# Loading half tiles of expert rows in one transfer instead of two, in the down stage of a PEER layer

## The diff under test

In the down stage, `load_whole` loads the 4 KB that a half tile has on each partition with one transfer of 512 KB. It waits for the splits of both quarters of the half tile that it overwrites and signals one semaphore, `raw_in[s][0]`. The first two half tiles are still loaded by quarters, as in the stages before. `split_down` takes the place of `split_hi` in the down stage: it waits for the whole half tile and then rounds one quarter, as before. VectorE's splits and the products are unchanged.

```diff
     def experts_sync(sp):
+        def load_whole(c, s, src):
+            sp.wait_ge(hi_done, 2 * c + 2)
+            sp.wait_ge(lo_done, 2 * c + 2)
+            sp.dma_start(raw[:, s].rearrange("p a b -> p (a b)"), src).then_inc(raw_in[s][0], 16)
+
...
         for s in range(RAW):
-            load_half(sp, C0 + s, s, expert_v[0, s])
+            if s < 2:
+                load_half(sp, C0 + s, s, expert_v[0, s])
+            else:
+                load_whole(C0 + s, s, expert_v[0, s])
...
                 for s in range(RAW):
-                    load_half(sp, C0 + 4 * i + s, s, expert_v[0, 4 * i + s])
-        load_half(sp, C0 + RAW, 0, expert_v[0, RAW])
+                    load_whole(C0 + 4 * i + s, s, expert_v[0, 4 * i + s])
+        load_whole(C0 + RAW, 0, expert_v[0, RAW])
...
         with sp.Fori(0, NK // 4) as i:
             for s in range(RAW):
-                load_half(sp, C0 + NK + 4 * i + s, s, expert_v[1, 4 * i + s])
+                load_whole(C0 + NK + 4 * i + s, s, expert_v[1, 4 * i + s])
...
-        halves(act, w_part, split_hi, between, after_pass)
+
+        def split_down(act, q0, k):
+            act.wait_ge(raw_in[k // 2 % RAW][0], 2 * q0 + 16 * (k // (2 * RAW)) + 16)
+            act.wait_ge(mm_done, q0 + k + 1)
+            nc.scalar.copy(hi[k % SPLIT][:], raw_quarter(k)).then_inc(hi_done, 1)
+        act.wait_ge(raw_in[1][1], 4 * C0 + 16)
+        halves(act, w_part, split_down, between, after_pass)
```

More of the change, by code:

```diff
@@ L1687, in stream @@
                 for s in range(RAW):
-                    load_half(sp, C0 + 4 * i + s, s, expert_v[0, 4 * i + s])
-        load_half(sp, C0 + RAW, 0, expert_v[0, RAW])
+                    load_whole(C0 + 4 * i + s, s, expert_v[0, 4 * i + s])
+        load_whole(C0 + RAW, 0, expert_v[0, RAW])
         spill(PAIR_U - 1, 1)
         for s in range(1, RAW):
-            load_half(sp, C0 + RAW + s, s, expert_v[0, RAW + s])
+            load_whole(C0 + RAW + s, s, expert_v[0, RAW + s])
         sp.wait_ge(w_mul, UP_CHUNKS + 4)
@@ L1701, in experts_sync @@
                     for s in range(RAW):
-                        load_half(sp, C0 + 8 * i + 4 * h + 4 + s, s, expert_v[0, 8 * i + 4 * h + 4 + s])
+                        load_whole(C0 + 8 * i + 4 * h + 4 + s, s, expert_v[0, 8 * i + 4 * h + 4 + s])
                         if first == 1 and h == 1 and s == 0:
```

## What the kernel has to compute

```python
act = jax.nn.gelu(jnp.einsum('cd,chkd->chk', hc, expert_u[idx]))
return jnp.einsum('chk,chkd->cd', gate * act, expert_v[idx])
```

## Where the time went without the edit

| | |
|---|---|
| time, median of 3 runs | 2220.94 us (2220.33 to 2221.99) |
| the profiled execution | 2219.33 us, span 2217.6 us, granted clock 0.993 |
| TensorE busy | 2187.3 us, 99% of the span |
| VectorE, ScalarE, GpSimd busy | 75%, 55%, 31% |
| chain that ended last | PE 74%, of which L2167 18% and L2171 10% (down stage) |
| transfers of `expert_v` tiles | 512 of 256 KB |

### One profiled run, no edit

How to read it: one execution, slowest core, us unless ns; L and a number is a source line. 1 busy time by engine, 2 the same in 40 slices (tenths; PEclk the granted TensorE clock), 3 DMA queues, 4 the chain that set the end, 5 groups by cost and what they waited for, 6 DMA issues and landing times.

```text
span 2217.6 us, 55792 instructions
## 1 busy us (share of the span) xinstructions
PE 2187.3 (99%) x16578; PEld 2141.8 (97%) x16578; DVE 1664.2 (75%) x3039; ACT 1215.7 (55%) x2217; POOL 680.1 (31%) x516
## 2 busy tenths in 40 slices
PE   9999999999999999999999999999999999999997
PEld 8999899999999999999999999999999999999997
DVE  8678778887766667888886444476778887888886
ACT  6445366667455444555555444454565655665664
POOL 0221100002011000688888888400624222111120
PEclk9999999999999999999999999999999999999998
DMA  7887766666556556787777888698889998888884
GB/s 239 281 292 237 247 188 209 196 215 224 182 191 205 170 167 183 187 182 182 189 180 178 199 184 183 164 335 276 242 277 330 329 322 294 285 287 295 300 282 170
DMA packets 337993, 514.36 MB, mean 232 GB/s; under 512 B 87276, under 2 KB 126564, under 8 KB 337772
## 3 DMA queue, kind: packets, MB, share of 16 engines
q1 hardware_dynamic: 263244, 427.59, 60.9%
q0 software_dynamic: 58016, 71.54, 12.8%
q10 hardware_dynamic: 16640, 14.16, 2.0%
HBM read 487.87 MB, written 25.24 MB: 231 GB/s over the span
## 4 chain that ended last, share of the span: by engine, by line
PE 74%; DVE 1%; DMA 0%; ACT 0%; issue 0%; DVEq 0%; SPq 0%; ACTq 0%
PE ps L2167 18%; PE ps L314 15%; PE ps L317 15%; PE ps L313 15%; PE ps L2171 10%; PE ps L2191 0%; DMA raw<-weights 0%; PE ps L1394 0%; ACT hi L296 0%; DVE lo L301 0%; DVE x L2148 0%; PE ps L2200 0%; DVE yc L1432 0%; DVE fin_r L374 0%; DVE x L2089 0%
## 5 line engine op out<-in xcount | busy, mean ns | idle before, releaser
L301 DVE TENSOR_TENSOR lo<-raw,hi 128x512 fp32r<-128x512 f32 x1504 | 1026.7, 694 | 462.3 <-ACT hi L296 436.7
L296 ACT CAST hi<-raw 128x512 fp32r<-128x512 f32 x1504 | 924.8, 620 | 720.6 <-PE ps L317 441.7
L313 PE MATMUL ps<-h_hi,hi 128*128 128x264 f32 (+1 forms) x3200 | 822.5, 286 | 1.0 <-DVE h_lo L950 1.0
L314 PE MATMUL ps<-h_lo,hi 128*128 128x264 f32 (+1 forms) x3200 | 821.0, 286 | 0.0
L313 PEld LDWEIGHTS ps<-h_hi,hi 128*128 128x128 f32 x3200 | 602.4, 188 | 7.8 <-issue 5.9
L314 PEld LDWEIGHTS ps<-h_lo,hi 128*128 128x128 f32 x3200 | 602.7, 188 | 0.3 <-issue 0.2
L317 PE MATMUL ps<-h_hi,lo 128*128 128x264 f32 (+1 forms) x3200 | 523.9, 285 | 6.6 <-DVE lo L301 6.6
L1726 POOL DMA_INDIRECT w_spill<-chosen,widx x256 | 440.2, 1719 | 266.6 <-DVE widx L1949 188.8
L2167 PE MATMUL ps<-whl,hi 128*128 128x432 f32 x2048 | 491.3, 362 | 1.7 <-ACT half_sum L1810 1.1
L317 PEld LDWEIGHTS ps<-h_hi,lo 128*128 128x128 f32 x3200 | 444.9, 188 | 8.7 <-DVE lo L301 8.7
L2167 PEld LDWEIGHTS ps<-whl,hi 128*128 128x128 f32 x2048 | 350.1, 191 | 10.4 <-issue 1.2
(11 more groups left out here) (302 smaller groups left out, 1726.0 us busy)
## 6 DMA issues: line engine op xcount, KB each, us to landing
raw<-u_tiles SPq DMA_DIRECT2D x512, 256.0 KB, 3.1
raw<-expert_v SPq DMA_DIRECT2D x512, 256.0 KB, 6.1
raw<-weights SPq DMA_DIRECT2D x480, 256.0 KB, 3.2
w_spill<-zeros ACTq DMA_DIRECT2D x16, 864.0 KB, 6.2
wld<-w_spill SPq DMA_DIRECT2D x32, 432.0 KB, 4.4
qb<-q_spill POOLq DMA_DIRECT2D x8, 512.0 KB, 6.2
w_spill<-chosen,widx POOLq DMA_INDIRECT x256
u_spill<-ust SPq DMA_DIRECT2D x128, 24.0 KB
```

The lines of the kernel that those rows point to most:

```text
L296: nc.scalar.copy(hi[k % SPLIT][:], raw_quarter(k)).then_inc(hi_done, 1)
L301: nc.vector.tensor_tensor(lo[k % SPLIT][:], raw_quarter(k), hi[k % SPLIT][:].bitcast(F32), ALU.subtract).then_inc(lo_done, 1)
L313: pe.matmul(out, a, rhs[0][:, first + j, 0:n], start=start and j == 0, stop=False)
L314: pe.matmul(out, a, rhs[1][:, first + j, 0:n], start=False, stop=False)
```

## Measured

Slower: a run takes 1.4% more time than it did.

The changed kernel takes 2253.05 us (median of 6 runs, 2250.37 to 2255.41) against 2221.47 us for the kernel before in the same session: a ratio of 1.0141, with a 95% interval from 1.0128 to 1.0154. It is slower by about 31 us, outside the range of the forecast. The span of the profiled execution went from 2217.6 to 2252.5 us.

A forecast was written before the change was run, and what follows sets the result against it. TensorE was taken to bound the down stage, with the changed loads only moving slack: 0 us on the path, perhaps 1 us at the start of the stage, so 2221.5 us expected, 2214 to 2230.

The forecast's parts named there:

- What bounds the stage: Down stage: TensorE sets the pace, 1.20 us a quarter; quicker transfers could give back at most about 4 us, 0.2%.
- The landing: Down stage: time for a transfer of 512 KB to land, estimated between 6.2 and 7.3 us.
- The time in the slot: Down stage: refill comes 0.62 + 0.69 us after the later split starts, leaving 7.1 us for landing, 8.3 before.
- The ring of splits as a cover: Down stage: the ring of 4 splits catches what the slack lacks, 3.0 us more before TensorE stops.
- The way to the other side: Down stage: VectorE's additions delay splits; some 10 of 256 half tiles stop TensorE about 1 us each, 2231 us; slower 0.18.

## Review

### Why the prediction was wrong

The forecast was 2221.5 us (2214 to 2230) and no change; the kernel took 2253.05 us, 1.0141 of the kernel before (1.0128 to 1.0154).

**The main cause.** With whole half tiles a slot of the ring of 4 is in use from the issue of its transfer until both quarters are split (rounded by ScalarE, the difference taken by VectorE), and between the two quarters ScalarE and VectorE do other work: a split of `W` (0.61 us on VectorE) and the addition of a gathered row (1.28 us). In one turn of the first pass that loop took 11.33 us (7.28 us for the transfer, 3.74 us for the splits, 0.3 us for issue and waits) and 10.8 us on the average of 230 us, while TensorE is through with the 4 half tiles of the ring in about 9.8 us. With those two operations moved to between two half tiles, and nothing else changed, the splits of a half tile took 2.55 us where they are shown and the kernel 2219.54 us, a ratio of 1.0000 (0.9985 to 1.0014) to the kernel before. The same move in the kernel before gave 0.9991 (0.9970 to 1.0013), so that the order has no gain of its own in which a loss could hide. The addition is the larger part: cut to an eighth of its columns it left 1.0046 (1.0018 to 1.0075), all of the gain in the first pass. That the place of this work is the cause is shown; through which end of the loop it acts is not, since the move also spread the refills, which then landed after 6.3 and 6.8 us instead of 7.2 and 7.1 (medians).

**What bounds the stage: right, but too narrow.** It was said that TensorE sets the pace and that ScalarE hardly waits for rows of experts (2.4 us). That holds for the kernel before, but says nothing about how far a loop is from taking the pace over. The longer of its two loops was about 9.1 us against 9.8 us.

**The landing: right.** 512 KB was put between 6.2 and 7.3 us. The chain of waits of the changed kernel goes through 14 transfers from 1640 to 1870 us: 9 of them took 7.1 to 7.3 us, the others 4.74 to 8.19 us. The Trainium skill, "DMA: Bandwidth & Descriptors", section "Anatomy of one DMA — SWDGE (gpsimd) path", gives a fit of 2.0 us plus the bytes by 436 GB/s, for transfers issued by GpSimd; worked out from it, an estimate for 512 KB is 3.2 us. The rows, of transfers that SyncE issues, show more than twice that with the DMA engines 0.86 busy, and the rows decide.

**The time in the slot: the step that failed.** The slack, the time that a transfer may take, was reckoned as 7 quarters of 1.20 us less 0.62 + 0.69 us for two splits, 7.1 us. This has only the splits between a landing and the refill: 1.20 + 1.31 = 2.51 us. The trace of the kernel before already showed the two other operations between the quarters of one half tile (at 1642.44 and 1642.97 us, the `lo` of the second quarter not before 1644.17), and they made it 3.74 us; the 0.3 us for issue and waits was left out too. In the kernel before, a quarter's buffer was given back by itself, so that only the second quarter bore them. With the two operations moved away the splits took 2.55 us, near the 2.51 us reckoned, and the kernel took 2219.54 us, near the 2221.5 us forecast.

**The ring of splits as a cover: wrong for a loop.** What was missing was to be caught by 3.0 us that the ring of 4 splits gives before TensorE stops. Such a ring covers a delay that comes once: with the two operations moved, ScalarE still waited 42.0 us for transfers in 230 us of the first pass, and TensorE did 1481 matmuls for 1496. A loop of 11.3 us falls 1.5 us behind in each turn of 9.8 us, and by this estimate the 3.0 us are used up after two turns; the changed kernel did 1367 matmuls in the 230 us. In the second pass the loss is small, 1537 matmuls for 1565, where in the kernel before the DMA engines were less busy as well (0.88 for 0.94). There the same work lies between the quarters, but the transfers landed sooner, after 6.2 and 6.6 us (medians).

**The way to the other side: named, but priced too low.** Additions that hold splits back while gathers share the DMA engines were given 10 stops of 1 us among 256 half tiles. That the additions hold the splits back is most of what the runs show; what the gathers' share of the DMA engines adds was not isolated. It was taken for an accident of a few half tiles, but the addition comes in a fixed place of the program: 96 of them, all but one between the two quarters of half tiles of the same two slots of the ring.

**What the runs rule out.** The size of the transfer is not the cause: 512 KB transfers with the other work moved cost nothing (1.0000), and with both waits of the change and two transfers of 256 KB the kernel took 2272.42 us, 1.0235 (1.0218 to 1.0252), more than with one of 512 KB. The Trainium skill says on the same page, section "Bandwidth", that transfers are to be batched to 1 MiB or more. No run here has 1 MiB; at equal waits the larger transfer was the faster one, 1.0141 with 512 KB for 1.0235 with 256 KB, but whether the size is the reason was not isolated. A larger transfer ties up a slot until its last quarter is split, and that is what cost the time here. Nor is it one wait alone: the later issue alone, in two transfers of 256 KB, cost 0.39% (0.23 to 0.55), the later start of the splits alone 0.62% (0.45 to 0.79).

### What to carry to other kernels

When a transfer is made larger, work out the whole loop of a buffer: landing, everything that the readers do in their order until the last read ends, and the issue; compare it with the time in which the bottleneck goes once round the ring. A ring of results behind it covers single delays and not a loop that is too long. Look in the timeline for work of other streams between the first and the last read of one buffer: done in order on the same engine, it counts as part of the loop. Moving it to between two buffers cost nothing here (0.9991 in the kernel before), and it spread the refills as well.

### What was not expected of the hardware

Twice the bytes in one transfer landed only about 1 us later in the same stretch of the first pass: medians of 7.1 and 7.2 us for 512 KB with the DMA engines 0.86 busy, against 6.2 us for 256 KB in the kernel before with the engines 0.94 busy. Refills that came more evenly landed sooner on fuller engines: 6.3 and 6.8 us for 512 KB with gaps of 1.8 and 3.0 us, the engines 0.92 busy. Two transfers of 256 KB, issued back to back, were hardly quicker as a pair than one of 512 KB: SyncE needed 0.34 us for the first, the second started 0.73 us after the buffer was free and landed 6.58 us after that, 7.31 us in all, for 0.21 + 7.28 = 7.49 us with one.
